# The rows of the modulation weight tiles are read in another order

### Which function is being tuned?

```python
def mixer_inputs(x, c, pos, w_mod, b_mod, norm1, w_in, ...):
    mod = jax.nn.silu(c) @ w_mod + b_mod
    sh1, sc1, g1, sh2, sc2, g2 = jnp.split(mod[:, None, :], 6, axis=-1)
    h = rms_norm(x, norm1) * (1.0 + sc1) + sh1
    z = h @ w_in
    ...

def layer_out(x, attn_o, pool_o, mods, w_out, norm2, w_gate, w_up, w_down):
    g1, sh2, sc2, g2 = mods
    x = x + g1 * (jnp.concatenate([attn_o, pool_o], axis=-1) @ w_out)
    h = rms_norm(x, norm2) * (1.0 + sc2) + sh2
    f = (jax.nn.silu(h @ w_gate) * (h @ w_up)) @ w_down
    return x + g2 * f
```

### What was edited?

The source of each modulation tile is viewed as `"(j e) n -> e j n"` with e = 16: the 128 partitions take rows 0, 16, 32, ..., 112, then 1, 17, ..., 113, and so on. Partition p = 8e + j holds row 16j + e of the block. The conditioning vector is loaded in the same order, so each partition of `cs` still belongs to the row of the tile beside it. When sixteen DMA engines take eight partitions each, the rows that they read at a time are adjacent.

```diff
         def feed(src, *dims, ends=None):
-            if len(src.shape) == 3:
+            if len(src.shape) == 3 and src.shape[0] == P:
                 src = src.rearrange("p a b -> p (a b)")
             stream.append((src, dims))
...
         mod_at = [0]
+        near = lambda w: w.rearrange("(j e) n -> e j n", e=16)
 
         def feed_mods(n):
             for _ in range(n):
                 i, k = divmod(mod_at[0], KD)
                 g = MOD_ORDER[i]
-                feed(w_mod[g, k], D, ends=f"mod{i}" if k == KD - 1 else None)
+                feed(near(w_mod[g, k]), D, ends=f"mod{i}" if k == KD - 1 else None)
                 mod_at[0] += 1
...
             act.dma_start(pages[:, :], t["pages"][0:1, :]).then_inc(s["pages_loaded"], 16)
-            act.dma_start(cT[:, :, :], t["cT"]).then_inc(s["c_loaded"], 16)
+            act.dma_start(cT[:, :, :].rearrange("p k g -> p (k g)"), near(t["cT"].rearrange("p k g -> p (k g)"))).then_inc(s["c_loaded"], 16)
             act.dma_start(wk[:, :, :], t["wk"]).then_inc(s["wk_loaded"], 16)
```

### What does the profiler show before the change?

The page is one execution under the profiler, slowest core; times in us unless marked ns, Lnnn a source line. Parts: engine busy times, 40 slices in busy tenths (PEclk is TensorE's granted clock), DMA queues, the critical chain, the costliest instruction groups (busy, mean ns, idle before and its releaser), DMA issues.

```text
span 858.1 us, 6660 instructions; the slowest of 8 cores (850.6 to 858.1 us)
## 1 busy us (share of the span) xinstructions
PE 630.5 (73%) x2915; PEld 203.8 (24%) x2915; DVE 87.9 (10%) x171; ACT 74.4 (9%) x138; POOL 25.5 (3%) x43
## 2 busy tenths in 40 slices
PE   1899999998787897959658676666666566666566
PEld 0433333222253252424113111111111122111111
DVE  1251112200021402100011000000000000000001
ACT  0331213000021200200010000000000000000000
POOL 7300000000010000000000000000000000000000
PEclk9988888888968968697989999999999999999999
DMA  8999999999999999999999999999999999999993
GB/s 264 325 331 340 341 338 337 337 337 338 340 335 330 344 336 343 337 339 338 342 343 336 339 342 337 343 340 341 337 341 335 341 340 341 336 338 339 342 331 116
DMA packets 40638, 283.83 MB, mean 331 GB/s; under 512 B 5133, under 2 KB 5166, under 8 KB 8610
## 3 DMA queue, kind: packets, MB, share of 16 engines
q1 hardware_dynamic: 38544, 276.46, 95.0%
q0 software_dynamic: 1392, 3.60, 1.4%
q10 hardware_dynamic: 674, 3.34, 1.2%
HBM read 282.90 MB, written 0.53 MB: 330 GB/s over the span
## 4 chain that ended last, share of the span: by engine, by line
DMA 80%; PE 17%; ACT 1%; DVE 1%; issue 0%; ACTq 0%; DVEq 0%
DMA ring<-in_w_mod 19%; DMA ring<-in_w_down 15%; DMA ring<-in_w_gate 15%; DMA ring<-in_w_up 12%; DMA ring<-in_w_in 6%; DMA ring<-in_w_out 5%; DMA ring<-in_w_q_b 3%; PE pair L783 3%; PE pair L819 3%; PE pair L1091 3%; DMA ring<-in_wv 3%; DMA wk<-in_wk 2%; PE pair L860 2%; PE pair L1044 2%; PE pair L862 1%; PE pair L1031 1%
## 5 line engine op out<-in xcount | busy, mean ns | idle before, releaser
L1091 PE MATMUL pair<-ring,h2T 128*36 128x512 f32 (+2 forms) x768 | 170.5, 572 | 92.4 <-DMA ring<-in_w_up 49.3
L783 PE MATMUL pair<-ring,cs 128*32 128x512 f32 x768 | 121.6, 734 | 34.0 <-DMA ring<-in_w_mod 25.6
L1044 PE MATMUL pair<-ring,aT 128*36 128x512 f32 (+1 forms) x336 | 81.4, 605 | 46.9 <-DMA ring<-in_w_down 45.6
L1091 PEld LDWEIGHTS pair<-ring,h2T 128*36 128x36 f32 (+1 forms) x768 | 41.6, 115 | 218.0 <-DMA ring<-in_w_up 84.9
L819 PE MATMUL pair<-wk,latT 128*128 128x512 f32 x128 | 69.7, 696 | 0.0
L783 PEld LDWEIGHTS pair<-ring,cs 128*32 128x32 f32 x768 | 21.2, 121 | 109.4 <-DMA ring<-in_w_mod 60.2
L860 PE MATMUL pair<-ring,xT 128*51 128x512 f32 (+1 forms) x128 | 36.5, 650 | 9.2 <-DMA ring<-in_w_in 7.8
L1044 PEld LDWEIGHTS pair<-ring,aT 128*36 128x36 f32 (+1 forms) x336 | 16.7, 113 | 109.6 <-DMA ring<-in_w_down 81.8
L1044 PE MATMUL pair<-ring,mixT 128*36 128x512 f32 (+1 forms) x128 | 30.7, 603 | 14.6 <-DMA ring<-in_w_out 14.5
L526 DVE TENSOR_REDUCE rk<-sqk 128x8 f32<-128x1024 f32 (+1 forms) x19 | 23.1, 1218 | 123.4 <-ACT sqk L365 123.4
L819 PEld LDWEIGHTS pair<-wk,latT 128*128 128x128 f32 x128 | 27.2, 224 | 30.3 <-issue 30.1
(11 more groups left out here) (246 smaller groups left out, 294.3 us busy)
## 6 DMA issues: line engine op xcount, KB each, us to landing
ring<-in_w_mod SPq DMA_DIRECT2D x96, 1024.0 KB, 25.6
ring<-in_w_gate SPq DMA_DIRECT2D x44, 1024.0 KB, 26.3
ring<-in_w_up SPq DMA_DIRECT2D x44, 1024.0 KB, 26.2
ring<-in_w_down SPq DMA_DIRECT2D x42, 1024.0 KB, 25.8
ring<-in_w_out SPq DMA_DIRECT2D x16, 1024.0 KB, 25.4
ring<-in_w_in SPq DMA_DIRECT2D x16, 928.0 KB, 23.9
ring<-in_w_q_b SPq DMA_DIRECT2D x3, 1024.0 KB, 28.2
xT<-in_xT ACTq DMA_DIRECT2D x2, 1040.0 KB, 30.6
```

The source lines that it names most:

```text
L783: ins = pe.matmul(B[6 + i % 2][32 * j:32 * j + 32, :], cs[:, k, :], w[:, j * BLK:(j + 1) * BLK], start=(k == 0 and not gated), stop=(k == ...
L1044: ins = pe.matmul(pair[1][h * HALF_AT:h * HALF_AT + M, a, :], lhsT, w[:, j * BLK:(j + 1) * BLK], start=first, stop=last)
L1091: ins = pe.matmul(out, rows_of(h2T[:, k, :], k == 0), w[:, i, h * w_:(h + 1) * w_], start=(k == 0), stop=(k == KD - 1))
```

### How fast was the old version?

| | |
|---|---|
| median of 3 runs | 856.53 us (855.46 to 857.63) |
| the profiled execution | 859.94 us |
| its span on the slowest core | 858.1 us (all cores 850.6 to 858.1) |
| busy: TensorE matmuls, VectorE, ScalarE, GpSimd | 73%, 10%, 9%, 3% of the span |
| moved by DMA | 283.83 MB, mean 331 GB/s |
| tiles of `w_mod` | 96 of 1024 KB, 25.6 us from issue to landing |

### What was predicted before the run?

The prediction took the weights' transfers, paced by the sixteen DMA engines, to bound the kernel. A 0.7% gain on the modulation tiles, 2 us, gave 856.5 - 2 = 854.5 us, with a range of 843 to 861 us.

### Did it help?

Slower: a run takes 17.1% more time than it did.

The change makes the kernel slower: 1004.21 us (median of 4 executions, 999.62 to 1007.37) against 856.85 us (855.46 to 857.63), a ratio of 1.1715 with a 95% interval of 1.1691 to 1.174. That is 147.4 us more.

The account below looks back on a forecast made before the run.

Parts of the forecast that it names:

- 64 KB as the forecast had it: Modulation tile reads: before the change engines read rows 64 KB apart at the same time, after it neighbours of 8 KB.
- the kernel is bound by the queue of weights: Whole kernel: weight transfers set the time, at 336 to 341 GB/s; each per cent of modulation tile rate is 3.0 us.
- The new order of the conditioning vector: Modulation matmuls: tile and vector permuted alike cost TensorE nothing; the vector's load is 16 KB, once.
- can act only through the rate of the reads: Modulation tiles: bytes, packets and partitions stay the same, so only which rows are read at the same time moves.
- the same partitions: Modulation tiles: 96 tiles of 1024 KB in rows of 8 KB go to the same partitions as before.
- The gain of 0.7% for neighbouring rows: Modulation tiles: runs of 128 KB read together may serve a shared memory limit a little better, 2 us gained.
- The way to the other side: Modulation tiles: neighbouring rows crowd one memory part, rate falls 3%, 9 us lost, 865.5 us; slower by over 0.3%: chance 0.20.
- The argument that equal rates of all tensors: Weight transfers, 60 to 800 us: 336 to 341 GB/s whatever tensor is read speaks for a limit caring little for order.

Follow-up runs that it names:

- the halves: Against the kernel before, each modulation tile came in two flat transfers on the sync queue, partitions 0 to 63, then 64 to 127: 1017.19 us, ratio 1.1669.

### Why was the prediction wrong?

The forecast was 854.5 us, a gain of 2 us; the kernel took 1004.21 us, 147.4 us more than before.

**The main cause.** The new view of a tile, 16 x 8 rows instead of 128, slows the modulation tiles to two thirds of their rate, 224 to 227 GB/s instead of 336 to 340, and the order of the rows in memory has no part in it that the runs can tell from scatter. With the order of before and only the source in that three-dimensional form the kernel took 1002.07 us (985.74 to 1006.60) against 864.43 us for the kernel before on the same chip: 137.6 us of the change's 147.4 us, or 121.3 us by its fastest execution. What the form changes is, by the reading that fits all the runs, which DMA engine writes which partitions. Flat transfers to 64 partitions at a time, order of before, gave the same loss (ratio 1.1669, 225 GB/s), while a three-dimensional form with an outer dimension of 128 gave a ratio of only 1.0075. Two transfers to a tile, as many and as large as those to 64 partitions but each over all 128, gave 1.012.

**How it adds up.** A tile is 1.0486 MB. At 338 GB/s it takes 3.10 us, at 225.5 GB/s (the mean of 224 and 227) 4.65 us; 96 tiles times 1.55 us are 149 us, against 147.4 us measured. The last modulation tile is issued at 510.6 us instead of 364.2 us, 146.4 us later; once these tiles have left the queue both kernels run at 338 to 341 GB/s until the weights run out.

**Why about half, by inference.** The median packet of 8 KB took 309 ns before and 594 ns after, 1.9 times as long, as if two engines shared one entrance into SBUF, the core's own memory that holds the tiles. It is the same with the form alone (575 ns) and with 64 (599 ns) or 32 (587 ns) partitions written at a time, and none of these packets took 330 ns or less between 60 and 120 us; in the two kernels with 4 KB packets over all 128 partitions the median packet took 159 ns, about half of 309. Sixteen engines at 309 ns could move 424 GB/s (16 x 8192 B / 309 ns), more than the 338 that came, so before, another limit ruled; half as many at that pace come to 212. The 224 to 227 measured lie 6 to 7% above that, so if pairs of engines share an entrance, either they don't wait for each other all the time or an entrance takes a little more than one engine brings; no run tells which. Transfers to 64 and to 32 neighbouring partitions both ran at about half of the 424 GB/s, 225 and 227 to 228. So 32 neighbours seem to lie over as many entrances as 64, which fits entrances that each serve a few neighbours and a few more 32 further on.

The Trainium skill, page SBUF — State Buffer, section Door 1: The DMA port swizzle, gives this map: a port serves four neighbouring partitions and the four that stand 32 further, and a step of 64 leads to the other port of a pair. By that rule 32 and 64 neighbours both reach eight of sixteen ports, and these two runs agree with it at 227 and 225 GB/s. The page DMA: Bandwidth & Descriptors of the Trainium skill, section The descriptor swizzle, states that a flat transfer to 128 partitions gives every engine just the eight partitions of one port. The profiles agree in that flat transfers over 128 partitions with 8 KB packets were never below 331 GB/s between 60 and 180 us; they don't name engines. By that deal most neighbouring engines would have read rows 32 KB apart before the change, and not 64 KB as the forecast had it; no run shows which rows an engine reads. By the port map of the Trainium skill eight neighbours to each engine would send the engine of partitions 0 to 7 and that of 32 to 39 to the same two ports; if both take their rows in step, they are at the same port at the same time, and all sixteen engines write into eight ports. That they stay in step is assumed here and no run shows it.

**What is shown and what is inferred.** Shown: the form alone, a source of 16 x 8 rows to a flat destination, brings nearly all of the loss; writing 64 or 32 partitions at a time brings the same rate and the same packet times. Inferred: that an outer dimension of 16 deals eight neighbouring partitions to each engine, and that this and the halves are slow for the same reason. No profile names the engine of a packet. Two things weren't tried: an outer dimension of 16 whose engines meet all entrances, and a source and a destination that differ in form with 128 outermost in both; so a cost of the mismatch itself isn't excluded.

**Point by point.**

- Right: the kernel is bound by the queue of weights, and what the tiles lose in rate arrives at the end in full (149 us by the sum above, 147.4 us measured). This is why a change of rate alone moved the time by 17%. The new order of the conditioning vector cost nothing either: its load landed 7.6 us after its issue, against 10.2 us before.
- The step that failed: that with the same bytes, packets and partitions the change "can act only through the rate of the reads". It put the write side at nothing without a reason: it took "the same partitions" of a tile for the same writes. The reads that it counted on moved nothing measurable (ratios of 0.9994 and 0.9997 for two other layouts in memory), and the writes, by the reading above, cost a third of the rate. Each row does go to its partition, but a transfer also has a deal, which engine carries which partitions, and by the reading above that deal hangs on the shape that the transfer is given. I asked only where the data come from, never how they enter SBUF.
- The gain of 0.7% for neighbouring rows wasn't seen. With the order of the change and 4 KB of padding the kernel took 1007.76 us, no better than with the form alone and the order of before (1002.07 us on the same chip). With a flat form, rows 128 KB apart ran at a ratio of 0.9997 (0.9982 to 1.0011) and rows 12 KB apart at 0.9994 (0.9984 to 1.0005). Whether adjacent rows would pay in a deal that doesn't collide stays open, but the memory was indifferent to each layout tried in the flat form.
- The way to the other side that I named, neighbouring rows crowding one part of the memory and 9 us lost, had the sign right and both mechanism and size wrong: 121 to 138 us of loss came without neighbouring rows.
- The argument that equal rates of all tensors mean a limit that cares little for order was borne out for flat transfers, and it should have warned that reordering reads had little to win. It said nothing of the write side, since all those tensors are written by the same flat transfers to 128 partitions.
- TensorE needed no model: its wait for modulation tiles rose from 25.6 to 109.6 us, and that for the unchanged tiles of the input projection in the same queue from 7.8 to 38.8 us.

### What carries over to other kernels?

When a transfer's view changes, ask not only which bytes go where but which outermost dimension it has and how many partitions are written at a time; here the large loads kept their rate only in transfers with an outer dimension of all 128 partitions. If the order of rows has to differ, lay them out so in memory and keep the transfer flat; rows 12 or 128 KB apart cost nothing here. In a profile the sign of this fault is a DMA share of 1.00 or more at a rate that has dropped by a third with the same packets, none of which takes the shortest time any more (309 ns for 8 KB here). The time of an issue is no such sign: it rose from 328 to 537 ns with the change, but with three dimensions and 128 outermost it was 539 ns at the least and 2656 ns in the median, and the tiles kept 327 to 330 GB/s.

### What did the runs show of the hardware that I had not expected?

- A source with an outer dimension of 16 to 128 partitions came at 224 to 233 GB/s between 60 and 180 us on the slowest core of each run, one of 128 at 325 to 340, with all sixteen engines busy in either.
- The packet times went with it: 8 KB packets took 309 ns in the median where the transfer covered 128 partitions flat, and 575 to 599 ns in every slowed kernel.
- 64 and 32 neighbouring partitions at a time take the same 225 to 228 GB/s, with 192 or 384 transfers.
- A pitch of 128 KB between the rows of a tile, for all modulation tiles and on all eight cores, changed the time by a ratio of 0.9997.
- Cutting the 8 KB packets of the modulation tiles into 4 KB costs little: 1.0075 with the same number of transfers, 1.012 with twice as many.
